# q|k and y transposed by DMA in a hybrid decoder layer, with the step's order written anew

## The diff under test

The rotated q|k of chunks 2 to 30, and y of chunks 0 to 30, are transposed by DMA from SBUF to SBUF, issued on SyncE's queue; TensorE's transposes and ScalarE's copies stay for the first two and the last q|k and for the last y. Within a step TensorE now does gv, scores, kv, v, o, q|k, and then x's transpose, rg, gg, out, mix and u, where before q|k came ahead of the scores. VectorE computes tmpz of a chunk one step later, behind the mask; GpSimd and SyncE follow. z is squared in two halves, each after its half of the output projection, and the table of sines is computed after z's squares.

```diff
@@ SyncE
+            def qk_transpose(g):
+                e.wait_ge(s_["pool_rot"], g + 1)
+                e.wait_ge(s_["pe_o"], g)
+                e.dma_start_transpose(out=qkT[:].rearrange("p (k t) -> p k t", k=8), in_=qk[g % 2][:]).then_inc(d_["qkT"], 16)
+
+            def y_transpose(c):
+                e.wait_ge(s_["dve_yg"], c + 1)
+                e.wait_ge(s_["pool_yr"], c + 1)
+                if c >= 3:
+
+                    e.wait_ge(s_["pe_z"], 2 * (c - 2))
+                e.dma_start_transpose(out=yT[c % 3][:].rearrange("p (k t) -> p k t", k=8), in_=y[c % 2][:]).then_inc(d_[f"yT{c % 3}"], 16)
...
+            for s in range(N0, G + LO + 1):
+                if s + 5 < G:
                     front(s + 5)
+                c = s - LO - 1
+                if c >= 0:
+                    if c < G - LO:
+                        e.wait_ge(s_["pool_res"], c + 1)
+                    else:
+                        e.wait_ge(s_["dve_res"], c - (G - LO) + 1)
+                    e.dma_start(out=out_d[c * 128:(c + 1) * 128, :], in_=xb[c % 3][:]).then_inc(d_[f"o{c % 3}"], 16)
                 if s - 2 < G:
...
+                if s < G - 1:
+                    qk_transpose(s)
+                if s - 1 < G - 1:
+                    y_transpose(s - 1)
@@ GpSimd
+            for s in range(N0, G + LO + 1):
                 g, c = s - 1, s - LO
                 if s < G:
                     lnr_(s)
+                if 0 <= c - 1 < G - LO:
+                    res(c - 1)
+                if g < G and has_state(g):
+                    state(g)
+                if s < G:
                     ln(s)
+                if s + 3 < G:
+                    rs(s + 3)
                 if g < G:
...
                     gnr_(g)
                 if s < G:
                     rot(s)
+                    x_(s)
                 if g < G:
                     yr(g)
@@ TensorE
-                qk_transpose(g)
...
                 project(b_gv(s), s, O_GV, "pe_gv")
...
+                scores(g)
+                if has_state(g):
+                    e.wait_ge(s_["dve_hT"], s + 1)
+                    kv(g)
...
+                project(b_v(s), s, O_RV, "pe_v")
+                e.wait_ge(s_["act_on"], g)
...
+                o_(g)
...
                     e.wait_ge(s_["dve_zt"], c)
                 qk_(s)
...
-                y_transpose(s - 1)
@@ ScalarE
-                qkT_(g)
-                yT_(s - 2)
...
-                if s % 4 == 3 and s // 4 + 1 < G // 4:
-                    table(s // 4 + 1)
                 if s == G - 1:
                     qkT_(s)
                 if c >= 0:
                     z(c)
+                if s % 4 == 3 and s // 4 + 1 < G // 4:
+                    table(s // 4 + 1)
...
+                for half in range(2):
+                    e.wait_ge(s_["pe_z"], 2 * c + half + 1)
...
+                    e.activation(out=junk[:, 0:512], in_=b_z(c)[:, half * 512:(half + 1) * 512], func=AF.Square, scale=1.0 / 32.0,
+                                 accum_out=zss[c % 2][:, half:half + 1]).then_inc(s_["act_z"], 1)
@@ VectorE
+                if s > N0 and s < G:
+                    ug_yg(s - 1)
+                if s < G:
+                    gv_stats(s)
+                if g < G:
+                    mask(g)
+                if c >= 1:
+                    zt(c - 1)
...
+                if s < G:
+                    lnb_(s)
+                if g < G and has_state(g):
+                    state(g)
+                if s < G:
+                    vp_(s)
+                if s + 3 < G:
+                    rt(s + 3)
+                if g < G:
+                    o_stats(g)
+                if s < G:
+                    rot_cos(s)
+                    rot_sin(s)
...
+                if g < G:
+                    gnb_(g)
+                if s + 1 < G:
+                    hT_half(s + 1)
```

More of the change, by code:

```diff
@@ L38 @@
     "c0 c1 c2 wa0 wa1 wa2 wa3 wq0 wq1 wq2 wq3 wq4 wq5 wq6 wq7 w_gv w_rv w_rg w_gg w_gu w_o gate s4 "
-    "x0 x1 x2 xb0 xb1 xb2 o0 o1 o2"
+    "qkT yT0 yT1 yT2 x0 x1 x2 xb0 xb1 xb2 o0 o1 o2"
 ).split()
@@ L116, in build_program @@
         gnb = [sb(f"gnb{i}", [128, 4]) for i in range(2)]
-        zss = [sb(f"zss{i}", [128, 1]) for i in range(2)]
+        zss = [sb(f"zss{i}", [128, 2]) for i in range(2)]
         zra = [sb(f"zra{i}", [128, 1]) for i in range(2)]
@@ L147, in build_program @@
         b_mix = lambda c: (p6, p3, p6)[c] if c < N0 else p6
-        b_yT = lambda c: p5 if c == 0 else p4
         b_z = lambda c: pr[:] if c in (G - 4, G - 2) else pq[:]
@@ L160, in has_state, with wait_qkT, wait_yT @@
             return g % NCH != NCH - 1
+        def wait_qkT(e, g):
+            if g < 2:
+                e.wait_ge(s_["act_qkT"], g + 1)
+            elif g == G - 1:
+                e.wait_ge(s_["act_qkT"], 3)
+            else:
+                e.wait_ge(d_["qkT"], 16 * (g - 1))
+        def wait_yT(e, c):
+            if c == G - 1:
+                e.wait_ge(s_["act_yT"], 1)
+            else:
+                e.wait_ge(d_[f"yT{c % 3}"], 16 * (c // 3 + 1))
         h4 = lambda ap: ap.rearrange("p (h d) -> p h d", h=4)
@@ L196, in _ @@
             load(s4b[:], s4[1:2, :], "s4")
-            for s in range(2, G + LO):
-                if s >= N0 and s + 5 < G:
-                    front(s + 5)
+            load(xb[0][:], x_d[0:128, :], "xb0")
+            qk_transpose(2)
+            y_transpose(0)
+            y_transpose(1)
+            for s in range(N0, G + LO + 1):
+                if s + 5 < G:
+                    front(s + 5)
+                c = s - LO - 1
+                if c >= 0:
+                    if c < G - LO:
+                        e.wait_ge(s_["pool_res"], c + 1)
+                    else:
+                        e.wait_ge(s_["dve_res"], c - (G - LO) + 1)
+                    e.dma_start(out=out_d[c * 128:(c + 1) * 128, :], in_=xb[c % 3][:]).then_inc(d_[f"o{c % 3}"], 16)
                 if s - 2 < G:
@@ L272, in yr @@
                 if g >= 2:
-                    e.wait_ge(s_["pe_yT"], g - 1)
+                    wait_yT(e, g - 2)
                 e.wait_ge(s_["pool_X"], g + 1)
@@ L323, in _ @@
             ln(2)
-            for s in range(N0, G + LO):
+            for s in range(N0, G + LO + 1):
                 g, c = s - 1, s - LO
@@ L327, in _ @@
                     lnr_(s)
+                if 0 <= c - 1 < G - LO:
[3 more added lines that the diff above has]
+                if s < G:
                     ln(s)
+                if s + 3 < G:
+                    rs(s + 3)
                 if g < G:
-                    if has_state(g):
-                        state(g)
                     gnr_(g)
@@ L334, in _ @@
                     rot(s)
+                    x_(s)
                 if g < G:
                     yr(g)
[L337 to L340, removed]
                 if 0 <= c < G:
                     zr_(c)
-                    if c < G - LO:
-                        res(c)
         @block.tensor
@@ L373, in scores @@
             def scores(g):
-                e.wait_ge(s_["act_qkT"], g + 1)
+                wait_qkT(e, g)
                 for h in range(4):
@@ L412, in y_transpose @@
                 for k in range(8):
-                    ins = e.transpose(b_yT(c).bitcast(BF16)[:, k * 128:(k + 1) * 128], y[c % 2][:, k * 128:(k + 1) * 128], identb[:])
+                    ins = e.transpose(p4.bitcast(BF16)[:, k * 128:(k + 1) * 128], y[c % 2][:, k * 128:(k + 1) * 128], identb[:])
                 ins.then_inc(s_["pe_yT"], 1)
             def out(c):
-                e.wait_ge(s_["act_yT"], c + 1)
+                wait_yT(e, c)
                 for half in range(2):
@@ L421, in out @@
                                        rhs=w_out[:, k, half * 512:(half + 1) * 512], start=(k == 0), stop=(k == 7))
-                ins.then_inc(s_["pe_z"], 1)
+                    ins.then_inc(s_["pe_z"], 1)
             def first_q0k0(k):
@@ L506, in _ @@
             project(b_u(2), 2, O_GU, "pe_u")
-            e.wait_ge(s_["act_gg"], 3)
-            y_transpose(0)
             e.wait_ge(s_["dve_yg"], 1)
             mix(2)
-            e.wait_ge(s_["dve_hT"], 4)
-            y_transpose(1)
             def gate_rows(half, n):
@@ L524, in _ @@
                 if s == N0:
-                    e.wait_ge(s_["dve_yg"], 2)
-                else:
-                    e.wait_ge(s_["act_gg"], s)
-                qk_transpose(g)
-                if s == N0:
                     e.wait_ge(s_["dve_ug"], 3)
@@ L533, in _ @@
                 project(b_gv(s), s, O_GV, "pe_gv")
-                if s in (4, 6):
-                    e.wait_ge(s_["act_on"], s - 1)
-                    gate_rows(0, s - 3)
+                if s == N0:
+                    e.wait_ge(s_["dve_yg"], 2)
+                else:
+                    e.wait_ge(s_["act_gg"], s)
+                scores(g)
+                if has_state(g):
+                    e.wait_ge(s_["dve_hT"], s + 1)
+                    kv(g)
```

(75 more changed lines are left out.)

## What the kernel has to compute

```python
h = rmsnorm(x, g_pre) * (1 + scale) + shift
gu, gv, gg, rq, rk, rv, rg = split(h @ w_in)        # 7 projections of 512 columns
# gMLP: within chunks of 128 positions
y_gmlp = gu * (tril(w_s) @ group_layernorm(gv) + b) * silu(gg)
# retention, chunkwise: 4 heads of 128
q, k = rotary(rq), rotary(rk) * Dh**-0.5
o = (q @ k.T * decay) @ v + (q @ state) * q_decay;  state = state * chunk_decay + k.T @ v
y_ret = group_layernorm(o) * silu(rg)
y = rmsnorm(concat([y_gmlp, y_ret]) @ w_out, g_post)
return x + gate * y
```

## Baseline

| | |
|---|---|
| time, median of 3 runs | 721.09 us (720.71 to 721.29) |
| the profiled execution: time / span of the core shown | 719.54 / 717.8 us |
| PE (TensorE) busy | 631.2 us, 88% |
| DVE (VectorE) busy | 449.6 us, 63% |
| POOL (GpSimd) busy | 418.1 us, 58% |
| ACT (ScalarE) busy | 365.9 us, 51% |
| granted TensorE clock, mean of the core | 0.970 |

### Profiler output for the unedited kernel

The page is one execution under the profiler, slowest core; times in us unless marked ns, Lnnn a source line. Parts: engine busy times, 40 slices in busy tenths (PEclk is TensorE's granted clock), DMA queues, the critical chain, the costliest instruction groups (busy, mean ns, idle before and its releaser), DMA issues.

```text
span 716.9 us, 13825 instructions; the slowest of 8 cores (714.0 to 717.8 us)
## 1 busy us (share of the span) xinstructions
PE 631.2 (88%) x3930; PEld 315.2 (44%) x3930; DVE 449.6 (63%) x1271; ACT 365.9 (51%) x720; POOL 418.1 (58%) x377
## 2 busy tenths in 40 slices
PE   0189779899898999899989999899989999899984
PEld 0123335454454555354444544455435545355432
DVE  1044726867686666666676667666676668666635
ACT  1233245556454666556654655565555555554442
POOL 2156362476565666576756666566666666576640
PEclk9999999999999999999999999999999999999988
DMA  8999999112223222122232232322212221111113
GB/s 143 199 313 212 178 157 177 60 39 72 69 89 89 89 89 77 59 68 70 84 89 89 90 89 89 90 82 70 86 37 83 89 89 59 60 60 60 59 59 147
DMA packets 24465, 70.05 MB, mean 98 GB/s; under 512 B 2120, under 2 KB 7624, under 8 KB 24392
## 3 DMA queue, kind: packets, MB, share of 16 engines
q1 hardware_dynamic: 15848, 55.54, 24.4%
q0 software_dynamic: 8544, 13.63, 13.0%
HBM read 66.02 MB, written 16.78 MB: 115 GB/s over the span
## 4 chain that ended last, share of the span: by engine, by line
DVE 31%; PE 23%; issue 21%; POOL 10%; DMA 6%; ACT 5%; SPq 1%; DVEq 1%; ACTq 0%; POOLq 0%
PE pq L359 8%; PE pr L359 4%; DMA stage<-w_ada 4%; ACT onb L681 3%; PE p L359 3%; DVE Bt L873 3%; POOL X L258 3%; DVE gnst L818 3%; PE pq L420 3%; DMA xf<-x 3%; POOL lnr L239 3%; DVE gnb L843 3%; DVE At L869 2%; DVE y L858 2%; DVE lnst L818 2%
## 5 line engine op out<-in xcount | busy, mean ns | idle before, releaser
L359 PE MATMUL pr<-w_in_sb,hT 128*128 128x512 bf16 x760 | 174.4, 379 | 0.1
L359 PE MATMUL pq<-w_in_sb,hT 128*128 128x512 bf16 x512 | 129.4, 410 | 18.4 <-DVE tmpz L917 17.5
L359 PE MATMUL p<-w_in_sb,hT 128*128 128x512 bf16 x520 | 124.9, 384 | 0.0
L420 PE MATMUL pq<-w_out_sb,yT 128*128 128x512 bf16 x480 | 108.4, 379 | 2.9 <-DVE tmpz L917 1.1
L359 PEld LDWEIGHTS pr<-w_in_sb,hT 128*128 128x128 bf16 x760 | 71.8, 98 | 76.9 <-issue 2.2
L284 POOL TENSOR_TENSOR xb<-xb,tmpz 128x1024 f32<-128x1024 f32 x28 | 66.3, 2366 | 47.4 <-DVE tmpz L917 47.4
L359 PEld LDWEIGHTS pq<-w_in_sb,hT 128*128 128x128 bf16 x512 | 52.0, 104 | 92.2 <-issue 44.0
L672 ACT ACTIVATE vh<-pr,lnb,lnr 128x128 f32<-128x128 f32 x120 | 45.1, 457 | 83.5 <-DVE lnb L833 83.5
L681 ACT ACTIVATE onb<-p,gnb,gnr 128x128 bf16<-128x128 f32 x128 | 48.1, 456 | 75.1 <-DVE gnb L843 75.1
L245 POOL TENSOR_TENSOR vln<-vh,lngB 128x512 bf16<-128x512 f32 x32 | 40.6, 1270 | 64.3 <-ACT vh L672 62.0
L420 PEld LDWEIGHTS pq<-w_out_sb,yT 128*128 128x128 bf16 x480 | 45.5, 97 | 64.1 <-issue 12.4
(11 more groups left out here) (131 smaller groups left out, 1022.4 us busy)
## 6 DMA issues: line engine op xcount, KB each, us to landing
xf<-x SPq DMA_DIRECT2D x32, 512.0 KB, 4.7
xb<-x SPq DMA_DIRECT2D x32, 512.0 KB, 3.9
out<-xb SPq DMA_DIRECT2D x32, 512.0 KB, 3.7
w_in_sb<-w_in POOLq DMA_DIRECT2D x10, 512.0 KB, 32.1
stage<-w_ada POOLq DMA_DIRECT2D x8, 512.0 KB, 13.7
stage<-w_ada POOLq DMA_DIRECT2D x2, 1024.0 KB, 51.7
w_out_sb<-w_out POOLq DMA_DIRECT2D x2, 1024.0 KB, 63.4
xb<-w_in SPq DMA_DIRECT2D x3, 512.0 KB, 11.8
```

Source lines behind the costliest of these rows:

```text
L359: ins = e.matmul(ps, lhsT=hT[c % 3][:, k, :], rhs=w_in[:, k, col0:col0 + 512], start=(k == 0), stop=(k == 7))
L420: ins = e.matmul(b_z(c)[:, half * 512:(half + 1) * 512], lhsT=yT[c % 3][:, k * 128:(k + 1) * 128], rhs=w_out[:, k, half * 512:(half + 1) * ...
```

## On the chip

New time over old: 0.9948, so faster.

The changed kernel takes 716.86 us (716.1 to 718.53), the kernel before 720.9 us on the same chip: a ratio of 0.9948, with a 95% interval of 0.9929 to 0.9966. It is faster, but by 4 us where 28 were forecast. Single executions in which the cores of one die were slower at a lower clock (778.83 us with the third buffer, 805.16 with mask and tmpz first, 718.03 with the table moved alone) are left out of every time given here.

The account below looks back on a forecast made before the run. TensorE was taken to bound the loop of 29 steps. Steps stay near 18.6 us, a new wait eating the transposes' gain; the table's 25 us and a few from the rest give 721 - 28 = 693 us, range 666 to 728.

Parts of the forecast that it names:

- the six long waits: Every fourth step, table ahead of z's squares: q|k waits 2.80 us for tmpz; moving the table saves about 25 us.
- A wait of 1 to 1.5 us per step: TensorE's q|k, behind mask and tmpz on VectorE, waits this long each step, eating the 0.9 us saved on transposes.
- the 0.9 us of transposes: TensorE loses 16 transposes per step, at most 0.61 us for eight, together some 0.9 us.
- A step stays near 18.6: Loop step length in us after the change, the new wait eating the gain from the removed transposes.
- With a few from the rest: A few us saved besides the table's 25 us, in the sum 721 - 28 = 693 us; source not named.
- The strongest way to the other side: q|k's transfer between rotation and next scores, 6 us room: at 8 us or more, about 735 us; slower overall 0.26.
- a lower clock in each step: The new wait lowers TensorE's clock as the 2.80 us did: steps 20 us and more, about 735 us; slower overall 0.26.

## Looking back

### Why the prediction was wrong

The direction was right. The time, 693 us, was 24 us too low, and the measured 716.86 lies inside the range of 666 to 728. Two terms of the sum failed: the table's new place was put at 25 us and is worth 12.5 to 15.8, and the start of the loop, put at nothing, costs 9.2.

The main cause of the small gain: the table's new place carries all of it, and the start gave most of that back. The work taken from TensorE in each step gave nothing, because waits for VectorE filled its place. By the ratios, times 720.9 us: putting the table back ahead of z in the changed kernel costs 12.5 us; taking away the wait for the first transpose of y (a third buffer for y) gains 9.2 us; 12.5 less 9.2 is 3.3 us, close to the 3.7 us by which the changed kernel is faster. That leaves a gain of about 0.4 us for all else. Counted from the other side, all else is a loss: the kernel before with the table's move alone took 704.94 us, the changed kernel with the third buffer 708.77, by the ratios 3.0 us more. The intervals of these two runs overlap, so neither figure is clear of the noise; either way the rest shows no gain that is clear of it.

- **"The table behind z takes away the six long waits, about 25 us."** In every fourth step of the kernel before, ScalarE computed the table ahead of z's squares, and q|k waited 2.80 us for tmpz. That the move shortens these waits was right (to 1.10 us), the size was not: the move alone, in the kernel before, took the time from 720.75 to 704.94 us, 15.8 us. The 4.4 us put on each long step came from comparing it with one ordinary step of 18.77 us. But the step behind each long one was only 18.2 us, and that was lost with the long step; and a step with a table still takes 19.7 us. The four steps together went from 78.4 to some 76 us. The prediction's own rows could have shown it: the 24 sums into tmpz span 451.3 us, and 23 steps of 18.77 make 431.7, so all that the long steps added was 19.6 us, not 25.
- **The start was not in the sum at all.** The first transposes of y are issued while weights still load: the issue of the second took 7.69 us, the first landed after 17.0 us, and VectorE's third y waited 10.72 us for its buffer. The first step of the loop took 25.1 us where it had taken 13.6. With a third buffer for y it took 14.4, and the kernel 708.77 us. I had priced the transfer by plain loads in mid-loop, and for q|k alone.
- **"A wait of 1 to 1.5 us per step that eats the 0.9 us of transposes."** This was right, and is the reason why two transposes and two copies a step could leave with no gain: TensorE's busy time in a step fell from 18.50 to 17.32 us, and it waits 0.95 us for the mask and 0.48 for tmpz. "A step stays near 18.6" was 18.86 us, where it had been 18.77. With tmpz moved ahead of ug and y's product behind the mask on VectorE, and nothing changed on TensorE, the kernel took 699.03 us and the step 18.29.
- **"With a few from the rest."** These 3 us did not come: what is left beside the table and the start is between a gain of 0.4 and a loss of 3.0 us.
- **The strongest way to the other side, a slow transfer of q|k,** did not happen: 3.0 us to landing in the loop, some 2.5 us ahead of the scores. The second half of it, a lower clock in each step, did not happen either: with waits of 0.95 and 0.48 us the granted clock stayed at 1.00 (2.4 GHz), and q|k took 3.61 us. But it happened in two of the last 24 steps: where TensorE had waited 1.43 and 1.02 us (403 to 405 us) or 1.30 and 0.48 us (519 to 520 us), q|k took 5.30 us, the granted clock of the step was 0.92 on average, and the steps took 21.3 and 20.9 us, 4.5 us above two ordinary ones.

Two of my expectations during the experiments fell too. I thought that after the change the table's place no longer mattered; it is worth 12.5 us, because z's mean stands in VectorE's queue ahead of the next step's ug. And I thought that mask and tmpz ahead of the statistics would gain 20 us; the kernel took 758.59 us, because vh (the normalized gv) then came late and TensorE waited 2.7 us a step for it.

Not tried, and open: what the DMA transposes are worth with the old order of the step, what the new order is worth without them, and whether the gains of the third buffer and of VectorE's new order add up in one kernel.

### What to carry to other kernels

Taking work from the busiest engine shortens a step only as far as the next engine's chain allows: add up, from the rows, what the other engine has to do between the same two points, and reorder that first. A transfer that takes 3 us in the loop can take 17 in the prologue, while the weights load; the first uses need a price of their own, and here one more buffer took the wait away. And in a change of many parts one small part may carry the whole gain: here the move of one call, the table's, was worth four times the change.

### What the runs showed of the hardware

- A DMA transpose of a 128x1024 bf16 tile (256 KB) from SBUF to SBUF took 3.0 us from issue to landing, beside 3.3 to 4.1 us of the plain 512 KB loads, but 17.0 and 19.8 us during the weight loads. SyncE needs 1.23 us to issue one in the loop, where a plain load takes 0.33, and 7.69 us for one of them during the weight loads. The Trainium skill, "Advanced Engine Details and Errata", section "X-Bar Transpose (TRN2)", says that transposing DMAs are as fast as plain ones; this trace does not settle it, since no plain transfer of 256 KB runs in the loop, and the longer issue is not in that sentence.
- VectorE's 128x4 operation lnb took 2.21 us instead of 0.152 (the median in the changed kernel) when it fell together with GpSimd's residual sum (403.14 to 405.48 us, in the run with mask and tmpz first): it ended as that sum ended. The Trainium skill, "SBUF — State Buffer", section "SBUF: two separate sides", says that VectorE and GpSimd share a pair of ports that one instruction holds to its end, also against a VectorE operation with two inputs in SBUF; lnb is one, and the trace agrees.
